# Norm of the keys in a gated DeltaNet layer: row sums by one product with ones, root and reciprocal on the full matrix

**Profiler page.** One profiled execution on the slowest core, in us unless ns is written; L12 is line 12 of the kernel. 1 busy time (PEld: TensorE's weight loads), 2 busy tenths in 40 slices (PEclk: granted clock), 3 DMA queues, 4 the chain that ended last, 5 costly groups with the idle time before them and its releaser, 6 DMA issues.

```text
span 1842.0 us, 29968 instructions
## 1 busy us (share of the span) xinstructions
PE 1806.9 (98%) x10742; PEld 1585.7 (86%) x10742; DVE 1177.2 (64%) x1403; ACT 893.3 (48%) x1039; POOL 249.5 (14%) x367
## 2 busy tenths in 40 slices
PE   8899999999999999999999999999999999999998
PEld 6688888888889788888888888888888888888887
DVE  6487697776866656566676655566656555555656
ACT  6645454455455544444444444444444444343455
POOL 4007143070431000000011000000000000000002
PEclk9999999999999999999999999999999999999999
DMA  7455546455465555655555555555555556565653
GB/s 250 139 174 168 159 141 196 123 173 155 150 197 172 182 196 182 194 181 194 172 191 197 193 185 192 183 182 183 190 193 191 189 183 195 183 195 182 217 175 134
DMA packets 103867, 332.94 MB, mean 181 GB/s; under 512 B 23185, under 2 KB 23329, under 8 KB 103521
## 3 DMA queue, kind: packets, MB, share of 16 engines
q1 hardware_dynamic: 88592, 320.57, 53.5%
q10 hardware_dynamic: 14096, 5.07, 1.2%
q0 software_dynamic: 1088, 6.03, 0.9%
HBM read 328.46 MB, written 3.16 MB: 180 GB/s over the span
## 4 chain that ended last, share of the span: by engine, by line
PE 91%; DVE 4%; issue 2%; ACT 2%; DVEq 0%; DMA 0%; ACTq 0%; SPq 0%
PE acc L301 52%; PE acc L306 27%; PE acc L319 4%; PE acc L324 2%; DVE wlo L294 1%; PE ps L635 1%; ACT whi L286 1%; PE acc L901 0%; PE acc L900 0%; PE acc L899 0%; PE ps L687 0%; PE ps L601 0%; PE ps L641 0%; DVE negm L1498 0%; DVE conv_q L1427 0%
## 5 line engine op out<-in xcount | busy, mean ns | idle before, releaser
L294 DVE TENSOR_TENSOR wlo<-raw,whi 128x1024 fp32r<-128x1024 f32 x604 | 755.4, 1268 | 449.2 <-ACT whi L286 445.8
L286 ACT ACTIVATE whi<-raw 128x1024 fp32r<-128x1024 f32 x604 | 625.9, 1055 | 511.1 <-PE acc L306 445.4
L301 PE MATMUL acc<-ax,whi 128*128 128x512 f32 x3072 | 777.9, 395 | 2.9 <-ACT whi L286 2.0
L301 PEld LDWEIGHTS acc<-ax,whi 128*128 128x128 f32 x3072 | 553.3, 189 | 105.4 <-issue 3.0
L306 PEld LDWEIGHTS acc<-ax,wlo 128*128 128x128 f32 x3072 | 419.0, 190 | 30.4
L306 PE MATMUL acc<-ax,wlo 128*128 128x256 f32 x3072 | 428.1, 282 | 0.0
L301 PE MATMUL acc<-fx,whi 128*128 128x512 f32 x704 | 176.3, 392 | 0.0
L301 PEld LDWEIGHTS acc<-fx,whi 128*128 128x128 f32 x704 | 126.6, 189 | 22.6
L967 ACT ACTIVATE t<-acc 128x512 f32<-128x512 f32 x80 | 47.8, 598 | 134.7 <-PE acc L306 131.3
L549 POOL TENSOR_TENSOR sqsum<-sqsum,t 128x512 f32<-128x512 f32 x16 | 22.1, 1381 | 637.6 <-ACT t L1282 637.6
L1395 DVE TENSOR_TENSOR t<-acc,t 128x512 f32<-128x512 f32 x80 | 55.3, 691 | 78.1 <-ACT t L967 77.7
(11 more groups left out here) (269 smaller groups left out, 1366.8 us busy)
## 6 DMA issues: line engine op xcount, KB each, us to landing
raw<-in_win SPq DMA_DIRECT2D x224, 512.0 KB, 3.6
raw<-in_wgu SPq DMA_DIRECT2D x176, 512.0 KB, 4.1
raw<-in_wd SPq DMA_DIRECT2D x88, 512.0 KB, 4.1
raw<-in_wb SPq DMA_DIRECT2D x32, 512.0 KB, 4.2
raw<-in_wo SPq DMA_DIRECT2D x32, 512.0 KB, 4.3
raw<-in_wpg SPq DMA_DIRECT2D x32, 512.0 KB, 3.9
raw<-in_wa SPq DMA_DIRECT2D x16, 512.0 KB, 4.6
blk_m<-inv_in ACTq DMA_DIRECT2D x16, 128.0 KB, 3.0
```

The source lines that it names most:

```text
L286: nc.scalar.activation(whi[:, s], raw[:, s], ACT.Copy).then_inc(hi_done, 1)
L294: nc.vector.tensor_tensor(wlo[:, s], raw[:, s], whi[:, s].bitcast(F32), ALU.subtract).then_inc(lo_done, 1)
L301: nc.tensor.matmul(o, whi[:, s, kt, m * P:(m + 1) * P], x[:, k].rearrange("p q n -> p (q n)"), start=begin, stop=False, skip_group_check=True)
```

**Timings so far.**

| what | us or share |
|---|---|
| time, median of 3 (lowest, highest) | 1848.9 (1844.15, 1851.63) |
| the profiled execution: its time, its span | 1843.6, 1842.0 |
| PE busy | 1806.9 (98%) |
| PE weight load busy | 1585.7 (86%) |
| DVE busy | 1177.2 (64%) |
| ACT busy | 893.3 (48%) |
| granted TensorE clock, mean | 0.997 |

**Reference program.**

```python
def l2norm(x):
    return x * lax.rsqrt(jnp.sum(x * x, axis=-1, keepdims=True) + EPS)
...
    q = l2norm(q.astype(f32)) * (dk ** -0.5)
    k = l2norm(k.astype(f32))
...
    m = jnp.where(strict, jnp.einsum('bhnid,bhnjd->bhnij', k_beta, k) * decay, 0.0)
```

**Modification.** The keys' squares go into the product with ones as they are (`k_rows`, without `k_columns`). ScalarE takes the root of sum plus eps from PSUM, a 128x512 bank at a time, into `t[1]`; VectorE takes the reciprocal there, 128x512 at a time, and multiplies with the keys. The column sums, the 128x8 operations and the diagonal are gone. `gram_m` and what follows it stand one step sooner (the first group: two, with `gram_q` one sooner), and TensorE does a group's new steps ahead of those of the group before.

```diff
-            def k_columns(g):
-                pe.wait_ge(qk_sq, 2 * g + 1)
-                columns(t[1], 1, qk_len)
-
             def k_rows(g):
-                pe.wait_ge(k_diag_done, g + 1)
-                rows(t[1], k_rows_out)
+                pe.wait_ge(qk_sq, 2 * g + 1)
+                if not isinstance(g, int):
+                    pe.wait_ge(delta_act, 3 * g - 1)
+                for b in range(2):
+                    mm(ps[0][:, b], ones[:], piece(t[1], b).rearrange("p h n -> p (h n)"), start=True, stop=True).then_inc(k_rows_out, 1)
...
# TensorE
-            START = {11: k_columns, 12: k_rows, 14: gram_m, 17: transpose_k, 21: gram_q, 23: q_columns, 27: transpose_v}
-            FIRST = {2: tok_columns, 11: k_columns, 14: k_rows, 16: gram_m, 19: transpose_k, 22: gram_q, 24: q_columns, 27: transpose_v}
+            START = {12: k_rows, 13: gram_m, 17: transpose_k, 21: gram_q, 23: q_columns, 27: transpose_v}
+            FIRST = {2: tok_columns, 12: k_rows, 14: gram_m, 17: transpose_k, 21: gram_q, 23: q_columns, 27: transpose_v}
...
+                if g is not None:
+                    for n, f in (FIRST if isinstance(g, int) else START).items():
+                        put(n, f, g)
                 if d is not None:
                     for n, f in FINISH.items():
                         put(n, f, d)
-                if g is not None:
-                    for n, f in (FIRST if isinstance(g, int) else START).items():
-                        put(n, f, g)
...
# ScalarE
             def k_root(d):
-                act.wait_ge(k_inv, d + 1)
-                f(length[:, 1], length[:, 1], ACT.Sqrt).then_inc(k_rooted, 1)
+                if isinstance(d, int):
+                    act.wait_ge(consts_made, 7)
+                for b in range(2):
+                    act.wait_ge(k_rows_out, 2 * d + b + 1)
+                    f(piece(t[1], b).rearrange("p h n -> p (h n)"), ps[0][:, b], ACT.Sqrt, bias=eps_col[:]).then_inc(k_rooted, 1)
...
-            START = {10: (silu_k,), 11: (decay_m,), 12: (k_root,), 16: (store_m,), 17: (load_m,), 18: (silu_q,),
+            START = {10: (silu_k,), 11: (decay_m,), 12: (k_root,), 15: (store_m,), 16: (load_m,), 18: (silu_q,),
                      20: (g_exp, decay_q), 25: (silu_v,), 29: (silu_z0,)}
-            FIRST = {10: (silu_k,), 12: (decay_m,), 13: (k_root,), 18: (store_m,), 19: (load_m, silu_q), 21: (g_exp, decay_q),
+            FIRST = {10: (silu_k,), 12: (k_root,), 13: (decay_m,), 16: (store_m,), 17: (load_m,), 18: (silu_q,), 20: (g_exp, decay_q),
                      25: (silu_v,), 29: (silu_z0,)}
...
# VectorE
-            def k_mean(g):
...
-                v.tensor_scalar(x, psf[0][:, 8:16], EPS, None, ALU.add).then_inc(qk_mean, 1)
...
-                v.reciprocal(x, x).then_inc(k_inv, 1)
...
-            def k_diag(g):
-                dve.wait_ge(k_rooted, g + 1)
-                diagonal(1, k_diag_done)
...
             def norm_k(g):
-                dve.wait_ge(k_rows_out, g + 1)
-                v.tensor_tensor(kn[:], psv[0], conv[1][:], ALU.mult).then_inc(k_normed, 1)
+                for b in range(2):
+                    dve.wait_ge(k_rooted, 2 * g + b + 1)
+                    v.reciprocal(piece(t[1], b), piece(t[1], b)).then_inc(k_inv, 1)
+                dve.wait_ge(k_inv, 2 * g + 2)
+                v.tensor_tensor(kn[:], t[1][:], conv[1][:], ALU.mult).then_inc(k_normed, 1)
...
-            START = {10: (diff_m,), 12: (k_mean, k_diag), 13: (norm_k,), 15: (make_negm,), 17: (diff_q,),
+            START = {10: (diff_m,), 12: (norm_k,), 14: (make_negm,), 17: (diff_q,),
                      18: (scale_k,), 22: (decay_q,), 24: (q_mean,), 25: (make_qkT,), 28: (scale_v,)}
-            FIRST = {11: (diff_m,), 13: (k_mean, k_diag), 15: (norm_k,), 17: (make_negm,), 19: (diff_q,), 20: (scale_k,),
-                     23: (decay_q,), 25: (q_mean, make_qkT), 28: (scale_v,)}
+            FIRST = {11: (diff_m,), 13: (norm_k,), 15: (make_negm,), 17: (diff_q,), 18: (scale_k,),
+                     22: (decay_q,), 24: (q_mean, make_qkT), 28: (scale_v,)}
```

More of the change, by code:

```diff
@@ L180, in build @@
     tok = at("tok", [P, 5, TILES, HEADS], F32)
-    length = at("length", [P, 3, 8], F32)
+    length = at("length", [P, 2, 8], F32)
+    eps_col = at("eps_col", [P, 1], F32)
     rcol = at("rcol", [P, TILES], F32)
@@ L232, in build @@
     qk_sq, g_stored, g_first_in, g_in = sem("qk_sq"), sem("g_stored"), sem("g_first_in"), sem("g_in")
-    qk_len, qk_mean, k_inv, k_rooted, k_diag_done, k_rows_out = (sem("qk_len"), sem("qk_mean"), sem("k_inv"), sem("k_rooted"),
-                                                                 sem("k_diag_done"), sem("k_rows_out"))
+    q_len, q_mean_done, k_rows_out, k_rooted, k_inv = sem("q_len"), sem("q_mean_done"), sem("k_rows_out"), sem("k_rooted"), sem("k_inv")
     k_normed, diff_done, decay_done, qdec_done = sem("k_normed"), sem("diff_done"), sem("decay_done"), sem("qdec_done")
@@ L461, in _ @@
             g.memset(bg[:], 0.0).then_inc(consts_made, 1)
+            g.memset(eps_col[:], EPS).then_inc(consts_made, 1)
             g.memset(pre[:, :, 0:4], 0.0).then_inc(consts_made, 1)
@@ L525, in _ @@
             pool.dma_start(gmw[:], gmw_d).then_inc(gm_in, 16)
-            pool.wait_ge(k_rows_out, NGROUPS)
+            pool.wait_ge(k_normed, NGROUPS)
             pool.dma_start(praw, pT_d).then_inc(p_in, 16)
@@ L619, in first_sum @@
                 sum_squares(0)
-            pe.wait_ge(consts_made, 6)
+            pe.wait_ge(consts_made, 7)
             def x_part(c):
@@ L628, in tok_tile, with k_rows @@
                 return ap[:, h, m * P:(m + 1) * P]
[L630 to L638, removed]
-                for b in range(2):
-                    last = mm(ps[0][:, b], ones[:], piece(src, b).rearrange("p h n -> p (h n)"), start=True, stop=True)
-                last.then_inc(signal, 1)
-            def k_columns(g):
-                pe.wait_ge(qk_sq, 2 * g + 1)
-                columns(t[1], 1, qk_len)
-            def k_rows(g):
-                pe.wait_ge(k_diag_done, g + 1)
-                rows(t[1], k_rows_out)
+            def k_rows(g):
+                pe.wait_ge(qk_sq, 2 * g + 1)
+                if not isinstance(g, int):
+                    pe.wait_ge(delta_act, 3 * g - 1)
+                for b in range(2):
+                    mm(ps[0][:, b], ones[:], piece(t[1], b).rearrange("p h n -> p (h n)"), start=True, stop=True).then_inc(k_rows_out, 1)
             def q_columns(g):
@@ L656, in q_columns @@
                 pe.wait_ge(ps_free, g + 1)
-                columns(t[0], 0, qk_len)
+                for h in range(GROUP):
+                    for m in range(TILES):
+                        c = 2 * h + m
+                        last = mm(psf[0][:, c:c + 1], tok_tile(t[0], h, m), ones[:, 0:1], start=True, stop=True)
+                last.then_inc(q_len, 1)
             def gram_m(g):
@@ L703, in merge32_a @@
                 pe.wait_ge(diagT_in, 16 * (d + 1))
-                pe.wait_ge(qk_mean, 2 * d + 2)
+                pe.wait_ge(q_mean_done, d + 1)
                 carry_wait(pe)
@@ L1086, in o_rt @@
                 act.wait_ge(o_mean, 3 * d + 3)
-                f(length[:, 2], length[:, 2], ACT.Sqrt).then_inc(o_root, 1)
+                f(length[:, 1], length[:, 1], ACT.Sqrt).then_inc(o_root, 1)
             def store_m(g):
@@ L1218, in u_part @@
             def u_part(b):
-                act.wait_ge(qk_mean, 2 * NGROUPS)
+                act.wait_ge(q_mean_done, NGROUPS)
                 act.wait_ge(gram_q_out, NGROUPS)
@@ L1434, in conv_b @@
                 return lambda g: convolve(c, p, g, 1)
-            def k_mean(g):
-                dve.wait_ge(qk_len, 2 * g + 1)
-                x = length[:, 1]
-                v.tensor_scalar(x, psf[0][:, 8:16], EPS, None, ALU.add).then_inc(qk_mean, 1)
-                dve.wait_ge(qk_mean, 2 * g + 1)
-                v.reciprocal(x, x).then_inc(k_inv, 1)
-            def q_mean(g):
[L1446 to L1452, removed]
-            def k_diag(g):
-                dve.wait_ge(k_rooted, g + 1)
-                diagonal(1, k_diag_done)
-            def norm_k(g):
-                dve.wait_ge(k_rows_out, g + 1)
-                v.tensor_tensor(kn[:], psv[0], conv[1][:], ALU.mult).then_inc(k_normed, 1)
+            def q_mean(g):
+                dve.wait_ge(q_len, g + 1)
+                v.tensor_scalar(length[:, 0], psf[0][:, 0:8], EPS, P * EPS, ALU.add, ALU.mult).then_inc(q_mean_done, 1)
+            def norm_k(g):
+                for b in range(2):
[3 more added lines that the diff above has]
+                v.tensor_tensor(kn[:], t[1][:], conv[1][:], ALU.mult).then_inc(k_normed, 1)
             def decay_q(g):
@@ L1544, in o_inv @@
                 dve.wait_ge(o_squared, d + 1)
-                v.tensor_reduce(length[:, 2], t[0][:].rearrange("p h (m n) -> p (h m) n", n=P), mybir.AxisListType.X, ALU.add).then_inc(o_mean, 1)
```

(7 more changed lines are left out.)

**After the run.** The kernel needs nearly the same time, 0.19% more.

| | before | after |
|---|---|---|
| median of 20 runs, us | 1847.8 | 1851.5 |
| lowest and highest, us | 1843.7, 1851.6 | 1849.3, 1852.9 |
| the profiled execution: its time, its span, us | 1843.6, 1842.0 | 1852.9, 1851.3 |
| DVE busy, us | 1177.2 | 1199.0 |
| granted TensorE clock, mean | 0.997 | 0.991 |

The ratio is 1.0019, with a 95% interval of 1.0013 to 1.0026: slower by 3.7 us of medians, which is within half a per cent. The two profiled executions lie at opposite ends of their kernels' spreads, so their difference of 9.3 us overstates the change; what follows takes single durations and waits from them, and differences of the whole time from the medians.

The account below looks back on a forecast made before the run. TensorE, busy 98% of the span, was taken as the bound; 3 us lost in the loop groups plus 4 in the first less 2.6 gave about 4.5 us more, 1853.5 us, range 1843 to 1863.

Parts of the forecast that it names:

- the wait that it named: TensorE waiting before `gram_m` for the normed keys: some 2.8 us in each loop group, nearly 6 us in the first.
- the column products on TensorE are saved: Sixteen column products of `k_columns` removed from TensorE in each group: 1.8 us a group, 7 us in all.
- the wait of 2.6 us on the scaled keys goes: `gram_q` waited once, 2.6 us, on the scaled keys; this should go, as they come earlier against it.
- TensorE comes too early to the product of the keys with themselves: Before `gram_m`: keys normed after about 9.7 us, TensorE's loop-group work 7.0 us; 3 us lost in loop groups, 4 in first.
- VectorE's lead covers its added work: VectorE carries 5.3 us more a group; its lead over TensorE in low parts should cover that.
- The strongest way to the other side: Clearly slower kernel: VectorE's work also holds up weights, 14 us, giving 1863 us; slower by over 0.5% had chance 0.30.
- the forecast of 4.5 us: Net change of the whole kernel: 3 + 4 - 2.6, so about 4.5 us more.

**Why the prediction was right.**

The forecast was 1853.5 us, 4.6 us above the kernel before as then timed; the medians differ by 3.7 us. The sign, the size and the wait that it named were right; one step of the argument was not, and one cost was missed.

- *Right: the column products on TensorE are saved, 1.8 us a group, and the wait of 2.6 us on the scaled keys goes.* Neither is in the trace after. With the reciprocals left out as well the kernel took 1833.9 us beside 1846.4 us for the kernel before. In the profiles of these two the stretch of the four groups is 10.4 us shorter than before: TensorE works 7.7 us less in it (407.0 for 414.7 us) and stands idle 2.7 us less.
- *Right: TensorE comes too early to the product of the keys with themselves.* Forecast were waits of 2.8 us in the loop groups and nearly 6 us in the first; the trace has 2.30 us three times and 6.28 us. The keys were normed 9.6 us after the start of the product with ones, against a forecast of 9.7 us. The reciprocal over 128x512 was forecast at 3.4 us from one of 128x256 that took 1.75 us, and took 3.32 us. The Trainium skill, "VectorE: DVE Perf Modes", section "First, the fixed hardware budget", says that the reciprocal is an iterative divide with a repeat count; the trace agrees in that 128x512 of it took 3.32 us where a sum of two tensors of that shape took 0.69 us.
- *Wrong: that VectorE's lead covers its added work, so that only the length of the chain counts.* The lead did cover the low parts of weights, of which it was said. But VectorE's other steps have no slack: in the kernel before it was busy 20.96 of the 21.21 us up to the scaled outputs of the third group, and TensorE already waited 0.2 us for them. With the product of the keys put back to its old, later steps the kernel took 1852.6 us, and TensorE waited the same 2.3 us a loop group on the scaled outputs instead. With a product by a constant in the place of the reciprocals, which makes the keys early, and 7.1 us a group of other reciprocals behind the keys it took 1857.3 us. The 6.6 us of reciprocals a group, less 1.6 us of work that went, are therefore the main cause of the outcome, at either of these places: left out, the change is worth 12.5 us; left in, it loses 3.7 us. The strongest way to the other side was put in terms of weights held up, 14 us in all, which no run showed; it was the delta-rule steps that were held up.
- *Missed: the clock behind a wait.* The sixteen products behind the four waits took 3.75, 2.96, 3.50 and 2.05 us instead of 1.95 us, at a granted clock of 0.50 in the first group. Over the four groups the same 2715 instructions of TensorE were busy for 413.6 us, against 407.0 us at full clock with the reciprocals left out, so the low clock cost 6.6 us in the profiled execution. With spare products in the waits, which keep TensorE at work, the kernel took 1846.9 us: a net 4.6 us less by medians, 2.6 us by ratios.

So the sum hit partly by luck. In the two profiled executions the stretch of the four groups took 7.0 us more after the change (429.0 for 422.1 us), and the terms are these. TensorE stood idle 8.0 us longer (15.4 for 7.4 us): 13.2 us of waits on the keys and 0.4 us more on the outputs, less the 2.6 us on the scaled keys, and less two waits of 0.9 and 2.0 us where the loop turns, which the forecast did not count. Its work at full clock was 7.7 us less (407.0 for 414.7 us). Waits and work alone, which is all that the forecast of 4.5 us held, thus come to 0.4 us; the other 6.6 us are the clock, which it left out.

That the medians lie only 3.7 us apart has to do with the kernel before: its profiled execution, at a mean clock of 0.997, was 4.2 us under its median. Of 37 executions of it timed beside the other runs, the 24 at a clock of 0.995 to 0.997 had a median of 1844.4 us, the 12 at 0.992 to 0.994 one of 1848.5 us, and one at 0.945 took 1846.8 us. So the longer times of the kernel before go with a lower clock too, which its profile does not show. Where in the kernel that clock falls stays open, as no kept trace has it, and so does why the two waits at the turn of the loop are gone.

**What to carry to other kernels.**

Before work is given to an engine because it idles a third of the whole time, look at whether it idles in that stretch: where its queue runs full from the new work to the next result that it owes, the work costs its own length, and moving the consumer later only moves the wait. A reciprocal belongs on the small shape, ahead of the spreading: over 128x8 it took 0.20 us, over 128x1024 6.6 us. When a wait of TensorE is priced, the slow products behind it belong to the price: here 6.6 us beside 13.2 us of waits.

**What the runs showed of the hardware.**

Equal waits did not cost equal clock. Three waits of 2.30 us on the normed keys were followed by sixteen products that took 2.96, 3.50 and 2.05 us; in the kernel before, a wait of 2.63 us was followed by the like at full clock (sixteen in 2.02 us). Behind a wait of 6.28 us, TensorE worked for 5.7 us at 0.50. The Trainium skill, "TensorE: Matmul & The Clock Gate", section "What's actually happening", says that the gate follows how busy the array has lately been; the runs agree, as the same products took 1.95 to 2.05 us in all four groups when TensorE had worked through most or all of the wait. Which of the equal waits drops the clock could not be told from these traces.
